# Two half steps of the memory projections beside an FFN chunk: side by side, or with two products between them

### What does this kernel compute?

```python
def swiglu(h, w13, w2):
    gate, up = jnp.split(h @ w13, 2, axis=-1)      # (B, S, D_FF) each
    return (jax.nn.silu(gate) * up) @ w2

def mem_cross_attn(h, mem_n, wq, wkv, wo):
    q = (h @ wq).reshape(bsz, seq, XATTN_HEADS, XATTN_HEAD_DIM)
    k, v = jnp.split(mem_n @ wkv, 2, axis=-1)
    s = jnp.einsum('bshd,bmhd->bhsm', q, k) * (XATTN_HEAD_DIM ** -0.5)
    p = jax.nn.softmax(s, axis=-1)
    return jnp.einsum('bhsm,bmhd->bshd', p, v).reshape(bsz, seq, d) @ wo

for i in range(2):
    x = x + 0.5 * swiglu(rmsnorm(x, ffn1_norm[i]), ffn1_w13[i], ffn1_w2[i])
    h = rmsnorm(x, mix_norm[i])
    x = x + (gmlp_mixer if i == 0 else short_conv_mixer)(h, ...)
    x = x + mem_cross_attn(rmsnorm(x, xattn_norm[i]), rmsnorm(mem, mem_norm[i]), ...)
    x = x + 0.5 * swiglu(rmsnorm(x, ffn2_norm[i]), ffn2_w13[i], ffn2_w2[i])
```

### What does the change do?

The first half step of a chunk moves from behind p2 to between p1 and p3; the second stays behind p2, ahead of p7. The load of the side weights is waited for at the first half step. ScalarE's copies of the first half step now stand ahead of its silu of the second half of tokens, and VectorE's keys of the first half step stand between w and y. The plan of loads, the slots, the banks and every instruction's work are as before. In products: before p5 p4 p1 p3 p2 h h p7 p6, after p5 p4 p1 h p3 p2 h p7 p6.

```diff
--- before.py
+++ after.py
@@ tensor_program, unit @@
                     product(pc, T1, S1, True, False, ("p1", *u))
+            n = side_step(s, j)
+            if n is not None:
+                loaded(("side", s.name, n))
+                half_step(s, 2 * n, (2 * pd, 2 * pd + 1))
             w.wait_ge(vec, "t3", *u)
             w.wait_ge(act, "s5", *u)
             product(pa, B12, A11, False, True, ("p3", *u))
...
             product(pb, B11, S2, False, False, ("p2", *u))
             mm.also("done", *name)
-            n = side_step(s, j)
             if n is not None:
-                loaded(("side", s.name, n))
-                for k in (2 * n, 2 * n + 1):
-                    half_step(s, k, (2 * pd, 2 * pd + 1))
+                half_step(s, 2 * n + 1, (2 * pd, 2 * pd + 1))
             w.wait_ge(vec, "w", *u)
@@ scalar_program, unit @@
                 memory_root(s)
+            n = side_step(s, j)
+            if n is not None:
+                half_step(s, 2 * n)
             w.wait_ge(vec, "g2", *u)
             e.activation(out=U_, in_=U_, func=AF.Silu).then_inc(act.sem, act.up("silu2", *u))
-            n = side_step(s, j)
             if n is not None:
-                for k in (2 * n, 2 * n + 1):
-                    half_step(s, k)
+                half_step(s, 2 * n + 1)
             w.wait_ge(gp, "g1r", *u)
@@ vector_program, unit @@
-            if more and n is None:
+            if n is not None:
+                keys(s, 2 * n)
+            elif more:
                 weight_sum(s, j + 1, "t1")
             w.wait_ge(mm, "p3", *u)
...
             e.tensor_tensor(out=U_, in0=PP(pb), in1=R2, op=ALU.mult).then_inc(vec.sem, vec.up("g2", *u))
             if n is not None:
-                for k in (2 * n, 2 * n + 1):
-                    keys(s, k)
+                keys(s, 2 * n + 1)
                 if more:
                     for which in ("t7", "t4", "t1"):
                         weight_sum(s, j + 1, which)
```

### Where does the old version spend its time?

One profiled execution on the slowest core, in us unless ns is written; L12 is line 12 of the kernel. 1 busy time (PEld: TensorE's weight loads), 2 busy tenths in 40 slices (PEclk: granted clock), 3 DMA queues, 4 the chain that ended last, 5 costly groups with the idle time before them and its releaser, 6 DMA issues.

```text
span 4868.5 us, 93447 instructions; the slowest of 8 cores (4835.9 to 4868.5 us)
## 1 busy us (share of the span) xinstructions
PE 4742.6 (97%) x37442; PEld 3633.3 (75%) x37442; DVE 2690.7 (55%) x4270; ACT 1021.2 (21%) x2131; POOL 1123.0 (23%) x1143
## 2 busy tenths in 40 slices
PE   5999999999999999999999999999999999999997
PEld 3787878778665877868787777877666668788785
DVE  6554545561546845727575554547444477467376
ACT  4110101156235100101420110104001351001014
POOL 0322323220000422404142322323000004224040
PEclk7899999999999999999999999999999999999999
DMA  5376867753331444434456676764344224444435
GB/s 131 74 131 109 148 111 135 124 103 64 81 93 27 88 79 86 85 74 88 82 107 112 128 129 115 146 111 84 73 79 105 69 42 83 78 86 88 84 71 115
DMA packets 98889, 465.03 MB, mean 96 GB/s; under 512 B 8992, under 2 KB 27680, under 8 KB 62624
## 3 DMA queue, kind: packets, MB, share of 16 engines
q0 software_dynamic: 69392, 402.71, 46.7%
q1 hardware_dynamic: 29072, 56.34, 3.6%
HBM read 836.53 MB, written 25.18 MB: 177 GB/s over the span
## 4 chain that ended last, share of the span: by engine, by line
PE 92%; DVE 2%; DMA 2%; ACT 2%; issue 1%; SPq 0%; POOL 0%; DVEq 0%; ACTq 0%; POOLq 0%
PE ps L506 42%; PE ps L569 25%; PE ps L406 10%; PE ps L615 5%; PE ps L460 2%; PE ps L687 2%; PE ps L631 2%; PE ps L704 2%; DMA vdr<-pool_sb 1%; PE ps L470 1%; DMA pool_sb<-w 1%; PE ps L475 1%; DVE t_sb L1252 0%; DMA x_sb<-x 0%; SPq L1693 0%
## 5 line engine op out<-in xcount | busy, mean ns | idle before, releaser
L506 PE MATMUL ps<-h_sb,pool_sb 128*128 128x257 bf16 (+1 forms) x10880 | 1273.9, 274 | 13.4 <-DVE pool_sb L1185 6.9
L569 PE MATMUL ps<-pool_sb 128*128 128x384 bf16 (+1 forms) x8448 | 1238.5, 310 | 3.1 <-DMA pool_sb<-w 3.1
L506 PEld LDWEIGHTS ps<-h_sb,pool_sb 128*128 128x128 bf16 x10880 | 1063.1, 98 | 161.4 <-issue 15.5
L569 PEld LDWEIGHTS ps<-pool_sb 128*128 128x128 bf16 x8448 | 826.5, 98 | 412.2 <-issue 4.2
L506 PE MATMUL ps<-pool_sb 128*128 128x257 bf16 x8160 | 962.6, 274 | 2.2 <-DVE t_sb L1252 1.4
L506 PEld LDWEIGHTS ps<-pool_sb 128*128 128x128 bf16 x8160 | 795.1, 98 | 116.5 <-issue 9.7
L1055 DVE SCALAR_TENSOR_TENSOR x_sb<-ps,x_sb 128x384 f32<-128x384 f32 (+1 forms) x768 | 386.1, 512 | 652.8 <-PE ps L569 652.7
L1529 POOL DMA_DIRECT2D pool_sb<-w x304 | 169.6, 559 | 1945.3 <-PE ps L569 931.8
L406 PE MATMUL ps<-h_sb,pool_sb 128*128 128x384 bf16 (+1 forms) x3648 | 550.7, 313 | 43.7 <-DVE h_sb L1124 31.6
L406 PEld LDWEIGHTS ps<-h_sb,pool_sb 128*128 128x128 bf16 x3648 | 356.6, 98 | 228.8 <-issue 52.0
L849 ACT ACTIVATE t_sb<-t_sb 128x514 f32<-128x514 f32 x170 | 107.4, 632 | 1161.7 <-DVE t_sb L1252 1161.7
(11 more groups left out here) (152 smaller groups left out, 3909.9 us busy)
## 6 DMA issues: line engine op xcount, KB each, us to landing
pool_sb<-w POOLq DMA_DIRECT2D x208, 1024.0 KB, 8.6
pool_sb<-w POOLq DMA_DIRECT2D x64, 576.0 KB, 5.6
pool_sb<-wk POOLq DMA_DIRECT2D x16, 1024.0 KB, 10.5
pool_sb<-wqT POOLq DMA_DIRECT2D x16, 1024.0 KB, 10.4
pool_sb<-wv POOLq DMA_DIRECT2D x16, 1024.0 KB, 10.7
pool_sb<-wo POOLq DMA_DIRECT2D x16, 1024.0 KB, 11.2
pool_sb<-conv_cv POOLq DMA_DIRECT2D x16, 1024.0 KB, 13.5
pool_sb<-w POOLq DMA_DIRECT2D x16, 768.0 KB, 7.8
```

The source lines that it names most:

```text
L506: i = e.matmul(PS[:, 2 * p + half, 0:n], lhs[:, kc, :], rhs[:, kc, half * HW:half * HW + n], start=start and kc == 0, stop=stop and kc == ...
L569: i = e.matmul(out[:, :n], W[:, hc, d % 2 * 128:d % 2 * 128 + 128], HID[:, hc, t0:t0 + n], start=hc == 0, stop=hc == size - 1)
```

### What were the times without the change?

| what | value |
| --- | --- |
| time, median of 3 runs | 4851.89 us |
| profiled execution's own time | 4870.03 us |
| its span, slowest core | 4868.5 us |
| TensorE matmul busy | 4742.6 us, 97% of the span |
| VectorE busy | 2690.7 us, 55% |
| ScalarE busy | 1021.2 us, 21% |
| GpSimd busy | 1123.0 us, 23% |
| share of TensorE in the chain that ended last | 92% |
| half steps, TensorE matmul busy (L460, L470, L475) | 117.7, 61.1 and 60.4 us |
| mean granted TensorE clock of the slowest core | 0.987 |

### What was predicted before the run?

The prediction took TensorE to bound the kernel everywhere, in the FFN stages with memory's work too. From 4851.9 us it took off 18.5 us of bank waits and added 43 us of side-weight waits: 4876 us, range 4834 to 4918 us.

### Did it help?

New time over old: 1.0046, so close to no change.

The kernel after took 4876.26 and 4874.35 us, the kernel before 4851.89 and 4849.96 us beside it; the ratio is 1.0046 with a 95% interval of 1.0029 to 1.0063, so 24 us more. (Two of each kernel's four executions had one die at a lower granted clock, which lifts the plain medians to 5049.63 and 4930.02 us; this and all later comparisons leave such executions out.) The profiled execution itself took 4876.26 us. Its matmuls are the same 37442; what differs is idle time of TensorE.

What follows compares the result with a forecast made beforehand.

Steps and rivals of the forecast that it cites:

- TensorE bounds the kernel, only its waits can change: Whole kernel: TensorE is the bound everywhere, in the FFN stages together with memory's work; its matmuls stay the same.
- The bank waits: Second half step of a chunk: TensorE's waits for ScalarE's copies, 11.5 and 7.0 us, vanish, giving back 18.5 us.
- The side weights are wanted 9.9 us after their issue: First half step: loads landing in 10.4 to 11.2 us make TensorE wait in some 62 chunks, 31 to 81 us, 43 taken.
- The w13 load behind may slow the side load, the one ahead no longer does: Loads around the side load: opposite effects of its two w13 neighbours, with 0.7 us taken as the wait per chunk.
- ScalarE's copy may wait for the store: Staging tile: its store is followed sooner by the next copy, which may wait a few tenths of a us in some chunks.
- The bank that the hidden product of the chunk ahead still reads costs tenths: First half step: it needs a bank the previous chunk's hidden product still reads, a few tenths of a us in some chunks.
- Sum 4876 us: Whole kernel: 4851.9 - 18.5 + 43 = 4876 us, with a chance of 0.94 for within 2%.
- The strongest other side: First half step: side load lands within 9.9 us, nothing waits, the 18.5 us gain stays whole, 4833 us; no separate chance given.

### Why the prediction had the time and not its parts

Main cause of the outcome, 24 us more (ratio 1.0046, interval 1.0029 to 1.0063): two transfers in the background became the last wait of the half steps. TensorE's waits there grew from 17.5 to 37.1 us (mean of the cores), of them 26.6 us for the load of the side weights (3.4 us of it under VectorE's name in the profile) and 10.2 us for ScalarE's copy, which stood behind the store of the staging tile. With the load cut in two and the store cut in two, the half steps still apart, these waits were 0.2 us and the kernel took 4834.3 us against 4849.9 us before (0.9968 by these medians; ratio 0.9953, interval 0.9919 to 0.9987). With the same two cuts but the half steps side by side, two executions took 4846.2 and 4847.0 us beside 4852.6 us. So the new order itself is worth some 10 us, and the transfers took more than that away.

Point by point:

- *TensorE bounds the kernel, only its waits can change*: right. The matmuls are the same, and the waits at the half steps account for 19.6 of 24 us.
- *The bank waits (the second half step waits until ScalarE has copied the first one's result out of the same two banks), 18.5 us, go away*: right in mechanism; with both transfers cut in two they fell from a mean of 17.5 us to 0 and the time by 15.6 us, while the waits at the products grew by 4.8 us. With the change as it is, they went away in 24 of 32 chunks only. In the other eight, where the chunk ahead filled the staging tile and it was stored to vdr (one of the two DRAM tensors that take the tile, the other is mdr), TensorE waits 1.5 us instead of 0.4 us (core 1: 11.6 us in 8 waits).
- *The side weights are wanted 9.9 us after their issue, and land in a median of 10.4 to 11.2 us, so each of 62 chunks waits about 0.7 us, 43 us in all*: the mechanism was right, the term was mis-sized at nearly double. The profile puts 23.2 us down to the load, in 15 to 19 chunks of a core, and 26.6 us with the waits that begin just behind a landing under VectorE's name, in 21 chunks. Two steps of it failed. First, the landing times were read on one core, 5. They differ from core to core, and the granted clock does not tell which are long: before the change the medians were 10.3 to 10.8 us on core 3 at 0.993, 8.9 to 9.9 us on core 1 at 0.993 and 8.7 to 9.4 us on core 4 at 0.986; over all eight cores they were 9.4 to 9.9 us, inside the deadline or on its edge. Second, a median was used as if every chunk had it: around a deadline of 9.9 us, loads that land earlier cost nothing and those that land later cost all of it. Summed load by load over 9.9 us, the landings of the kernel before give 28.6 us a core, by our estimate, and those after the change 25.2 us. The worst in the chain took 12.18 and 13.49 us. With the half step one product later, a deadline of 11.7 us, the waits for the side weights were 2.6 us.
- *The w13 load behind may slow the side load, the one ahead no longer does*: the two were netted to little by guess, and that held. Over all cores the median landing of wqT rose by 0.5 us, the other three moved by less than 0.1 us.
- *ScalarE's copy may wait for the store, a few tenths of a us in some chunks*: this is the step that failed, as the sum took it at nothing. It measured 10.2 us directly, 17.8 us once the load's waits were gone, and with the store cut in two alone the time fell from 4875 to 4850 us. The prediction took the store's deadline to come nearer. It does not: the second half step, which wants the bank, stands as far behind as before, some 13.2 us after the store's issue. What changed is the landing of the stores to vdr: beside the same loads one took 11.7 us before and 14.6 us after, when the side load was issued 1.72 us ahead of the w13 load and no longer 4.03 us. The kernel before with nothing changed but a side load issued one half step later shows the same: vdr store at a median of 13.5 us instead of 11.8 us on core 1, ratio 1.0031 (1.0010 to 1.0053). Nearness alone is not the whole cause, though: the stores of the other side, to mdr, have the same bytes and the same distance to the loads, in 128 packets of 4 KB and not 256 of 2 KB, and their median went from 11.6 to 11.0 us. The Trainium skill, "DMA: Bandwidth & Descriptors", section "Queues, rings and completion order", says that each DMA engine takes turns between the queues that have work for it, a packet at a time; these rows agree so far as the store with twice the packets, on another queue than the loads, is the one that lands later beside more of the loads (14.6 us), but they do not show the turns themselves.
- *The bank that the hidden product of the chunk ahead still reads costs tenths*: right, and less than that. Of the 3.7 us that the profile puts down to VectorE at the half steps, 3.4 us are the load's; with the load cut in two 0.2 us are left.
- *Sum 4876 us*: the time was 4874 to 4876 us, but by luck, as errors of opposite sign cancel. The load's term was 16 us too high; the store (10.2 us) and the waits at the other lines (3.8 us) were taken at nothing. A sum that comes out does not confirm its terms.
- *The strongest other side, that loads land in time, 4833 us*: did not come. The kernel with both transfers cut in two took about that, 4834.3 us. What this alternative left out was the store: with the load's waits alone removed the kernel took 4857.1 us.

What stays open: why the kernel with the store cut in two alone gained 25 us while its waits at the half steps fell by some 19.5 us and those at the other lines by 1.8 us; whether the vdr stores lose and the mdr stores do not because of their packets, as no run stored the same data in another form; and what the two cuts are worth in the old order, where only two executions could be compared, 4846.2 and 4847.0 us against a median of 4852.6 us.

### What carries over to other kernels?

When work moves earlier in a loop, list for each buffer it touches where its transfer is issued, how long it takes to land and what waits for it, stores included, and check what else the move puts next to that issue: here the order of TensorE's work set the spacing of three transfers. Read landing times on every core and as a spread against the deadline, not as the median of one core. Where a wait is put down to an engine, look whether a transfer landed in the same moment. Where two transfers are both near their deadline, removing one wait pushes time onto the other (with the load cut in two the copies' waits rose from 10.2 to 17.8 us), so judge fixes together.

### What did the runs show of the hardware?

- A store of 512 KB to vdr landed in 11.7 us when a load of 1 MB had been issued 4.2 us ahead of it, and in 14.6 us when it had been issued 2.0 us ahead, with another load of 1 MB issued 0.2 to 0.3 us ahead of the store in both. A shift of 2.2 us in issuing cost 2.9 us in landing.
- A store of the same size to mdr, in packets of 4 KB and not 2 KB, lost nothing by the same shift: a median of 11.6 us before and 11.0 us after on core 1.
- The vdr data in two stores of 256 KB, one issued two products and a half step earlier, landed on core 1 in 2.6 to 4.8 us for the earlier half and in 12.9 to 14.9 us for the half issued beside the loads; the profile then put down 14.3 us to the side loads, where it had been 23.2 us.
- Landing times of the same loads differ between cores at the same granted clock of 0.993: medians of 8.9 to 9.9 us on core 1 and 10.3 to 10.8 us on core 3.
